# Reordering the key norms, the compressed scores and the score scaling in the sparse-attention stage of a two-block network

**Trace summary.** One profiled execution on the slowest core, in us unless ns is written; L12 is line 12 of the kernel. 1 busy time (PEld: TensorE's weight loads), 2 busy tenths in 40 slices (PEclk: granted clock), 3 DMA queues, 4 the chain that ended last, 5 costly groups with the idle time before them and its releaser, 6 DMA issues.

```text
span 1803.6 us, 33035 instructions
## 1 busy us (share of the span) xinstructions
PE 1754.6 (97%) x13528; PEld 1662.8 (92%) x13528; DVE 1224.4 (68%) x2050; ACT 915.9 (51%) x1612; POOL 111.4 (6%) x149
## 2 busy tenths in 40 slices
PE   7999999998899999999999999999999998999998
PEld 6999999888589998999999889999999997699998
DVE  7977786765877766766456467665677657767664
ACT  7655455533764454544445445444454445555452
POOL 2001320200010001000100010000000010000000
PEclk9999999998999999999999999999999998999999
DMA  5215656532035556555544234555455562145563
GB/s 174 82 36 176 234 185 199 189 129 71 1 118 186 188 188 209 168 173 175 191 136 152 73 116 154 175 175 190 139 186 185 189 201 94 47 152 188 187 192 125
DMA packets 76470, 276.36 MB, mean 153 GB/s; under 512 B 8672, under 2 KB 9824, under 8 KB 76192
## 3 DMA queue, kind: packets, MB, share of 16 engines
q1 hardware_dynamic: 75168, 270.57, 45.4%
q0 software_dynamic: 288, 2.30, 0.4%
q10 hardware_dynamic: 864, 1.38, 0.2%
HBM read 273.16 MB, written 1.05 MB: 152 GB/s over the span
## 4 chain that ended last, share of the span: by engine, by line
PE 85%; DVE 10%; DMA 2%; ACT 2%; issue 2%; ACTq 0%; DVEq 0%
PE acc L1917 43%; PE mix L1917 18%; PE acc L1913 5%; PE acc L1914 3%; DVE scr L409 3%; DVE wl L2203 2%; PE acc L1937 2%; DMA arrived<-in_w 1%; PE mix L2018 1%; PE stat L1968 1%; PE mix L1937 1%; PE mix L2009 1%; PE acc L2009 1%; PE mix L803 1%; PE acc L1959 1%
## 5 line engine op out<-in xcount | busy, mean ns | idle before, releaser
L2203 DVE TENSOR_TENSOR wl<-arrived,wh 128x1024 fp32r<-128x1024 f32 x514 | 636.4, 1238 | 392.4 <-ACT wh L2063 379.3
L2063 ACT ACTIVATE wh<-arrived 128x1024 fp32r<-128x1024 f32 x514 | 541.8, 1057 | 596.9 <-DMA arrived<-in_w 596.0
L1917 PE MATMUL acc<-xh,wh 128*128 128x256 f32 (+1 forms) x1504 | 431.6, 287 | 0.2
L1917 PE MATMUL acc<-xh,wl 128*128 128x256 f32 (+1 forms) x1504 | 428.5, 285 | 0.0
L1917 PE MATMUL acc<-xl,wh 128*128 128x256 f32 (+1 forms) x1504 | 428.2, 285 | 0.0
L1917 PE MATMUL acc<-hx,wh 128*128 128x256 f32 (+1 forms) x1664 | 302.9, 283 | 0.0
L1917 PEld LDWEIGHTS acc<-xh,wh 128*128 128x128 f32 x1504 | 285.8, 190 | 4.8 <-issue 3.5
L1917 PEld LDWEIGHTS acc<-xh,wl 128*128 128x128 f32 x1504 | 286.0, 190 | 0.0
L1917 PEld LDWEIGHTS acc<-xl,wh 128*128 128x128 f32 x1504 | 285.1, 190 | 0.2
L1917 PE MATMUL mix<-xh,wh 128*128 128x256 f32 (+1 forms) x960 | 274.4, 286 | 1.0 <-DVE wl L2203 0.9
L1917 PE MATMUL mix<-xh,wl 128*128 128x256 f32 (+1 forms) x960 | 272.8, 284 | 0.0
(11 more groups left out here) (452 smaller groups left out, 2247.0 us busy)
## 6 DMA issues: line engine op xcount, KB each, us to landing
arrived<-in_w SPq DMA_DIRECT2D x514, 512.0 KB, 3.4
scr<-in_cmp_w POOLq DMA_DIRECT2D x1, 2048.0 KB, 9.7
x<-in_x ACTq DMA_DIRECT2D x4, 272.0 KB, 7.9
out<-x SPq DMA_DIRECT2D x8, 128.0 KB, 1.8
par<-in_par ACTq DMA_DIRECT2D x1, 235.0 KB, 8.3
scr<-in_positions POOLq DMA_DIRECT2D x1, 128.0 KB, 7.5
scr<-in_cmp_w POOLq DMA_DIRECT2D x1, 32.0 KB, 10.4
scr<-in_w_gate POOLq DMA_DIRECT2D x1, 32.0 KB, 2.1
```

The lines of the kernel that those rows point to most:

```text
L1917: ins = nc.tensor.matmul(bank(name, t)[:, 0:L - c], w_part[:, h.slot, w], v_part[:, k, c:], start=(k == 0 and w_part is wh and v_part is h ...
L2063: nc.scalar.activation(wh[:, h.slot, :], raw(h.slot), ACT.Copy).then_inc(w_hi, 1)
L2203: nc.vector.tensor_tensor(wl[:, h.slot, :], raw(h.slot), wh[:, h.slot, :].bitcast(F32), ALU.subtract).then_inc(w_lo, 1)
```

**Starting point.**

- median of 3 runs: 1805.38 us
- lowest, highest: 1799.72, 1807.66 us
- the profiled execution: 1805.38 us, span 1803.6 us
- PE busy: 1754.6 us (97%)
- DVE busy: 1224.4 us (68%)
- ACT busy: 915.9 us (51%)
- chain that ended last, by engine: PE 85%, DVE 10%, ACT 2%, DMA 2%, issue 2%
- mean granted clock of TensorE: 0.986

**Reference program.**

```python
    proj = h @ w_in
    q = proj[..., :qd].reshape(bsz, seq, H, dh).transpose(0, 2, 1, 3)
    kv = proj[..., qd:qd + kvd].reshape(bsz, seq, 3, 2, G, dh).transpose(2, 3, 0, 4, 1, 5)
    gates = jax.nn.sigmoid(proj[..., qd + kvd:].astype(jnp.float32)).reshape(bsz, seq, 3, H)
    q = partial_rope(rmsnorm(q, q_gain), positions)
    k = partial_rope(rmsnorm(kv[:, 0], k_gain[:, None, None, None, :]), positions)
    ...
        s_c = jnp.einsum('bgrqd,bgnd->bgrqn', qc, k_cmp) * scale
        p_c = masked_softmax(s_c, cmp_end[None, :] <= t[:, None])
        o_c = jnp.einsum('bgrqn,bgnd->bgrqd', p_c, v_cmp)
        ...
        s_s = jnp.einsum('bgrqd,bgqkd->bgrqk', qc, k_s) * scale
        p_s = masked_softmax(s_s, tok <= t[:, None])
        o_s = jnp.einsum('bgrqk,bgqkd->bgrqd', p_s, v_s)
        ...
        s_w = jnp.einsum('bgrqd,bgkd->bgrqk', qc, kw) * scale
        p_w = masked_softmax(s_w, mask_w)
        o_w = jnp.einsum('bgrqk,bgkd->bgrqd', p_w, vw)
        ...
        return g[0] * o_c + g[1] * o_s + g[2] * o_w
```

**Modification.** Four things change. (1) ScalarE and VectorE handle root and reciprocal of the key norms after the gate tile instead of before it. (2) The compressed scores of six of the eight head pairs are issued before the last query rotation instead of after the first scores. (3) The mask-and-minimum instruction no longer multiplies by the inverse norm: its scale is 1.0. The minima of a pair are multiplied by `nqr` in one small instruction behind them, and the exponential takes `-nqr` (a new tile, `nqm`) as its scale instead of -1.0. The semaphore `n_min` rises by 2 per pair behind the small instruction, instead of by 1 per unit. (4) In the first turn of the loop over pairs, `scores(3)` comes before the transposes instead of after them.

```diff
@@ nsa @@
-        nqroot, nqr = (sumsq[:, 32 * n:32 * n + 32] for n in range(2))
+        nqroot, nqr, nqm = (sumsq[:, 32 * n:32 * n + 32] for n in range(3))
@@ nsa_pe @@
+            pe.wait_ge(n_kc, 2)
+            compressed_scores(0, 6)
             pe.wait_ge(acc_used, TILE["nsa_q"] + 8)
             small("p", 13)
             mean(13)
...
             pe.wait_ge(n_used, len(SMALL))
             scores(0)
-            pe.wait_ge(n_kc, 2)
-            compressed_scores(0, KD)
+            compressed_scores(6, KD)
             scores(1)
             scores(2)
             for p in range(PAIRS + 1):
...
-                if 0 < p < PAIRS - 3:
+                if p + 3 < PAIRS:
                     scores(p + 3)
                 if p < PAIRS:
                     turned(2 * p)
                     turned(2 * p + 1)
-                if p == 0:
-                    scores(3)
@@ nsa_act @@
-            rooted(0)
             act.wait_ge(n_gate, 1)
             nc.scalar.activation(tg[:, 1, META:], tg[:, 0, META:], ACT.Sigmoid).then_inc(n_sig, 1)
             ahead(BASE["nsa_gate"])
+            rooted(0)
...
-                    nc.scalar.activation(nP[:, n % 4, s], nS[:, n % 4, s], ACT.Exp, scale=-1.0, bias=nstat[:, at_:at_ + 1],
+                    j, h, b = UNITS[n]
+                    r = 16 * qt + 2 * j + h
+                    nc.scalar.activation(nP[:, n % 4, s], nS[:, n % 4, s], ACT.Exp, scale=nqm[:, r:r + 1], bias=nstat[:, at_:at_ + 1],
                                          accum_out=nstat[:, 48 + at_:49 + at_]).then_inc(n_exp, 1)
@@ nsa_dve @@
                     step(nc.vector.reciprocal(nqr, nqroot))
+                    step(nc.vector.tensor_scalar(nqm, nqr, -1.0, None, ALU.mult))
...
-            inverse(0)
             dve.wait_ge(used, BASE["nsa_gate"] + 1)
             nc.vector.tensor_tensor(tg[:, 0, META:], bank("nsa_gate", 0)[:, 0:SEQ], rx[:, META:], ALU.mult).then_inc(n_gate, 1)
             dve.wait_ge(n_gate, 1)
             dve.sem_inc(acc_used, 1)
             ahead(BASE["nsa_gate"])
+            inverse(0)
...
                 for n in (2 * p, 2 * p + 1):
-                    j, h, b = UNITS[n]
                     dve.wait_ge(n_s, n + 1)
                     if n >= 4:
                         dve.wait_ge(n_exp, 2 * n - 6)
                     for qt in range(2):
                         s = slice(P * qt, P * qt + P * (qt + 1))
-                        r = 16 * qt + 2 * j + h
-                        ins = nc.vector.tensor_tensor_reduce(nS[:, n % 4, s], score_bank(n)[:, s], nmask[:, s], nqr[:, r:r + 1], 3e38, ALU.add,
+                        ins = nc.vector.tensor_tensor_reduce(nS[:, n % 4, s], score_bank(n)[:, s], nmask[:, s], 1.0, 3e38, ALU.add,
                                                              ALU.min, nstat[:, 2 * (n % 4) + qt:2 * (n % 4) + qt + 1])
-                    ins.then_inc(n_min, 1)
+                step(ins)
+                first = 2 * (2 * p % 4)
+                v = nstat[:, first:first + 4].rearrange("p (h q) -> p h q", h=2)
+                factor = nqr.rearrange("p (q j h) -> p j h q", q=2, h=2)[:, UNITS[2 * p][0]]
+                nc.vector.tensor_tensor(v, v, factor, ALU.mult).then_inc(n_min, 2)
```

**Effect.** Change in run time: +0.53%.

| | before | after |
|---|---|---|
| median | 1804.8 us (20 runs) | 1812.43 us (20 runs) |
| lowest, highest | 1798.91, 1810.66 us | 1807.5, 1821.32 us |
| ratio to the kernel before | | 1.0053, 95% interval 1.0039 to 1.0066 |
| the profiled execution | 1805.38 us, span 1803.6 us | 1811.26 us, span 1809.1 us |
| PE, DVE, ACT busy | 1754.6, 1224.4, 915.9 us | 1754.9, 1221.0, 923.6 us |

The kernel is slower by 0.53% by the ratio, which is taken over more executions than the twenty of each median (53 of the kernel after, median 1813.03 us); the two medians of the table differ by 7.6 us, or 0.42%. TensorE's busy time is the same, ScalarE's is 7.7 us more.

What follows compares the result with a forecast made beforehand. TensorE was taken to bound the first part of the affected stage (about 130 of 1803.6 us). Terms 2.5 - 1.0 + 0.5 gave +2 us on 1805.4, hence 1807 us, range 1800 to 1813, with 0.88 for within 0.5%.

Steps and rivals of the forecast that it cites:

- a wait at the key norms: At the broadcast of the key norms, TensorE would wait some 2.5 us for the later reciprocal, with no gap to regain it.
- the earlier compressed scores: After the query tiles, products issued before the last rotation would start the centring near 444.4 instead of 445.95; about 1 us gained.
- +0.5 us in the loop over pairs: Loop over pairs: the small product adds 3.5 us of VectorE in all, mostly absorbed in its 5.5 us of waits for ScalarE.
- the 2 us that were added up: Whole change: 2.5 - 1.0 + 0.5 = +2 us on 1805.4, a tenth of a per cent.
- a second table load: ScalarE at the key norms: the root behind the sigmoid should need another load, 1.28 us, ending about 396.97; reciprocal done about 399.2.
- a risk towards 1813: At the key norms: a TensorE wait at 396 may cost a stretch at the low clock, towards 1813 us.
- twelve of sixteen products: Compressed scores moved ahead of the last rotation, delaying it, the first scores and the minima by about 2 us.
- scoring the fourth pair ahead of the first transposes: First turn of the loop over pairs: it falls where TensorE waits anyway; no separate cost given.
- strongest way to the other side: Root's second load doesn't matter and earlier compressed scores stop the clock falling to 0.50 after 442: some 5 us, 1800.
- 0.23 us per pair for the small product on VectorE: Loop over pairs: new four-column product costs 0.17 us plus a completion wait, about 0.23 per pair, 3.5 us in all.

**Why the prediction was wrong.**

The forecast was 1807 us, in a range of 1800 to 1813 and with no change beyond half a per cent, as a sum of +2.5 us for a wait at the key norms, -1.0 us for the earlier compressed scores, and +0.5 us in the loop over pairs. Measured were 1812.43 us against 1804.8, a ratio of 1.0053 (1.0039 to 1.0066): slower by 9.6 us, 7.0 to 11.9. The time lies at the upper end of the range, and the slowdown is several times the 2 us that were added up.

**Main cause.** The attention stage has become longer by 6.0 us in the profiled execution (119.97 us against 114.02, gate tile to last split), in three parts: 2.75 us at the key norms, where TensorE now waits for a later root and reciprocal; 1.24 us from the last query tile to the fifth pair, from the moved scores; and 1.96 us in the rest of the loop over pairs, from the new scaling and a fall of the clock. Outside the stage little changed: 0.8 us less ahead of it, 0.2 us more behind it. With the root order, the moved scores or the scaling put back alone, the stretch in which each acts returned to its length in the kernel before or just below it: 42.78 us (42.79 before), 29.73 (30.01) and 41.23 (41.22). Of the 6.0 us, 2.5 were forecast at the key norms; the difference to the forecast is 2.2 us at the moved scores and 1.5 us in the loop.

**The wait at the key norms was right, and it is the largest part.** The prediction said that a root behind the sigmoid needs a second table load, and that TensorE would wait 2.5 us at the first broadcast. It waits 2.72 us, behind eviction 0.42, sigmoid 0.42, weight split 1.04, load 1.28, root 0.47 and reciprocal 1.74 us, 5.4 us in all, against which TensorE has the remaining 2.8 us of one tile. With root and reciprocal put back the wait was gone and the stretch took 42.78 us as before. What was under-sized is what follows: in three of six traces with this order the granted clock had fallen from 1.00 to 0.50 by the end of the wait, and the stretch took 46.7 to 47.0 us instead of 45.5, so that the order costs 2.7 or about 4 us. In the other three the clock fell 1 to 2 us behind the wait, and this cost nothing more: between the gate tile and the last query tile the clock stood at 0.50 for 6.8 us in all, as long as in the five traces without the wait, against 10.2 us in the first three. In the prediction the clock stood only as a risk towards 1813.

On the table load, the Trainium skill (ScalarE: Activation LUTs, section "What ACT_TABLE_LOAD costs") gives about 1283 ns for the load itself, the same for every set. The trace agrees: 1.28 us for the load ahead of the sigmoid and for the one ahead of the root. The same sentence adds about 1380 ns of drain to each switch of tables, which the trace does not bear out: the activations on either side of the load stand 0.02 us from it, so the switch took some 1.3 us.

**The compressed scores were wrong in sign; this is the step that failed first.** The prediction let twelve of sixteen products fill an idle time of TensorE and let the centring start 1.5 us earlier, with 1 us left of it. The centring began 9.22 us behind the eviction of the last query tile, after 9.31 us before: 0.1 us earlier. Over all traces it began later, at 9.9 us in the mean with the moved scores (five) and 8.8 us without (six). The products took 2.87 us at the full clock and held up the last rotation (VectorE waits 2.92 us for it), so that the first scores came 2.9 us later, not 2. They used to run at the full clock and fell into the slow stretch: 1.65 us instead of 0.93. In two traces the slow stretch began among the moved products, which then took 4.0 and 4.15 us. Then VectorE waits 0.37 us for ScalarE in the compressed branch, which it didn't before.

The second move failed too. The prediction said that scoring the fourth pair ahead of the first transposes falls where TensorE waits anyway. These scores reuse the banks of the second pair and wait 2.06 us for its minima, with the first transposes behind them. What those read was ready 3.1 us before they began; in the kernel before TensorE waited 0.17 us for it and began at once. The wait of 1.51 us ahead of the second pair's transposes is gone in return.

With both moves put back, and all else changed, the stretch from the last query tile to the fifth pair took 29.7 us instead of 31.25; over all traces 30.0 us without the moves (six) and 31.6 us with them (five). So +1.5 us stood where -1.0 was forecast. How they divide between the two moves is not shown. The prediction priced the products at the clock at which they ran in the trace, but not the instructions that they pushed behind the fall of that clock. Its strongest way to the other side, that the earlier products keep the clock from falling, went the other way: in this stretch the granted clock stood at 0.50 for 17.1 us in the mean with the moves and 12.0 us without, which can be a part of the price.

**The loop was wrong in size, since the wrong engine was priced.** The prediction counted 0.23 us per pair for the small product on VectorE. The trace shows that VectorE's bill is about even, as the small product takes 0.17 us and some 0.1 us of idle time: the mask-and-minimum takes 286 and 420 ns instead of 346 and 480 now that its scale is a constant, four times per pair. The charge is on ScalarE, where the exponential went from 407 and 508 ns to 496 and 599 ns by reading its scale from a column, 0.36 us per pair, and the prediction had no term for it. The Trainium skill has this price on the same page and in the same section: each operand that is read through a pointer adds about 93 ns to an activation. The trace agrees, with 89 and 91 ns. In steady turns it is hidden: two pairs take 6.32 us in both kernels. It comes out where the loop is irregular, in the wait for the fifth pair's values (2.06 us instead of 1.67) and in the last pairs: with the column as the only change to the kernel before, the rest of the loop took 0.73 us more, and with the whole new scaling 0.76 us. That the forecast of 0.5 us is close to this is luck, as it stood for a cost on VectorE that isn't there. The further 1.2 us in the profile of the kernel after are a stretch of some 3.4 us at a granted clock of 0.50 behind that wait. It came in three of six traces with the new scaling and in none of the five without. In a trace with the wait filled by eight products of constant tiles it didn't come, but neither did it in two traces with the wait left open, so what sets it off is not shown, nor, with so few traces, that it comes from the scaling.

**What is left open.** The parts sum to 6.0 us; the first timing gives 9.6 us (7.0 to 11.9), a second one, beside other kernels, 6.0 us (2.9 to 9.2). Over all executions the kernel after has a mean granted clock of 0.983 and the kernel before 0.985 to 0.987. Of 53 executions of the kernel after 19 took 1814 us or more, up to 1821; of 86 of the kernel before, timed beside the experiments, 4 did, up to 1814.4. One long execution of a relative (the kernel before with the new scaling, 1814.2 us) had its extra 7 us near 1000 us, far behind the change, at a clock of 0.66 where the kernel before has 1.00. A plain delay of 4.7 us at the end of the stage didn't lower the clock (mean 0.986) and cost 4.2 us (0.9 to 7.2), so a shift of the later stages isn't the reason. No long execution of the kernel after itself was caught in a profile, and why they come more often stays unsettled. Nor does the root order moved alone show in its median (ratio 1.0004, 0.9985 to 1.0022), though its trace has the wait and 3.9 us more in the stretch.

**What to carry to other kernels.**

Before work is moved earlier or later on an in-order engine, write down every step between the event that now releases it and its consumer, and compare that sum with the work that the consumer's engine still has; here 5.4 us stood against 2.8. Where work is moved ahead of other work that is ready, ask what it waits for itself: here the moved scores waited 2.06 us for their banks, with ready transposes behind them. Where a change turns a constant into a column, or a column into a constant, price the operand on both engines: it went the other way for each. And where the granted clock falls in the stretch, ask which instructions the change moves behind the fall: here the same eight products took 1.65 us instead of 0.93.

**What the runs showed of the hardware that was not expected.**

- VectorE's mask-and-minimum instruction is 60 ns shorter with a constant scale than with a scale from a column: 286 against 346 ns at 128 columns, 420 against 480 ns at 256.
- A wait of TensorE of 2.72 us was followed by a granted clock of 0.50 in all six traces that have it: in three by the end of the wait, in three some 1 to 2 us after the work had begun again. In the five traces without the wait the clock was 1.00 there, and fell only 14 to 21 us behind the gate tile's eviction. The same kernel, run twice, did the one and the other.
- A table load of ScalarE follows directly on the activation before it and is followed by the next one after 0.02 us (394.90, 1.28 us, then 396.20).
